# A two-layer hybrid block on one core: scan head rearranged, sums of squares spread by a ones matrix, routing on both token blocks at once, conditioning chunks reordered

## The chip, the cores and the metric

The kernel is written in Bass, with every engine's program and every wait on a semaphore by hand, and runs on 1 core of one Trainium2 chip. The metric is device microseconds (us) of one execution; a lower number is better. TensorE (PE) does the matrix products into PSUM, VectorE (DVE) and ScalarE (ACT) the work on rows, GpSimd (POOL) some products and one DMA queue, SyncE (SP) the other DMA queue.

## The reference

All arithmetic is fp32, with 256 latent and 256 context tokens, 1024 wide. Layer 0 is a gated convolution beside windowed attention, then a dense SwiGLU; layer 1 is a bidirectional scan, then the two best of eight experts.

```python
def rmsnorm(x, g):
    return x * lax.rsqrt(jnp.mean(x * x, -1, keepdims=True) + EPS) * g
def modulate(x, g, shift, scale):
    return rmsnorm(x, g) * (1 + scale) + shift
# per layer: shift, scale and gate from silu(c) @ ada_w + ada_b, six slices
x = x + g1 * mixer(modulate(x, norm1_g, sh1, sc1))
x = x + g2 * ffn(modulate(x, norm2_g, sh2, sc2))
# scan, per chunk of 128 tokens and group of heads
cb = einsum('bclgn,bcsgn->bcgls', cc, bc)
y_diag = einsum('bcgrls,bcsgrp->bclgrp', cb * lmat, xdt)
chunk_states = einsum('bclgn,bclgrp->bcgrpn', bc, xdt * decay_end)
state = state * dec + chunk_states                 # context first, then latent
y_off = einsum('bclgn,bcgrpn->bclgrp', cc, prev) * decay_in
# experts
top_v, top_i = lax.top_k(h @ router, 2)
out += gates[..., e:e+1] * swiglu(h, wg[e], wu[e], wd[e])
return rmsnorm(x, final_g)
```

## The kernel before

The latent stream stands with its channels on the partitions: `XT` is 8 tiles of 128 channels by 512 tokens, `HT` the normalized and modulated copy. Weights come in units of 1 MB; ScalarE rounds each to a high part and VectorE subtracts for the low part (`split`, `ahead(n)`, L1495 on VectorE and L1123 on ScalarE), and TensorE makes three products for each (L481 to L483). `ahead(n)` splits unit n + 2 into the pair of buffers that unit n has left.

The stages follow one another. **Conditioning**: four chunks of 2 MB give the first shift and scale; `ada_chunk` (L506) multiplies a chunk, `ada_rows` copies the row, `ada_fold` (L521) turns it. Between them stand the first sums of squares (`first_sums`, L469; `sums`, L460, elsewhere) and `spread_rms` (L476), which spreads 1/rms over the partitions by a product of ones with a diagonal. **Projections** into the scan: units `U_XBC` 0 to 11, two tiles each; `conv_tile` (L1538 to L1540, VectorE) makes the taps, ScalarE the Silu, `to_tokens` (L769) transposes tiles 0 to 19, and `token_copy` copies them out of PSUM banks 4 and 6.

**The scan** goes over four groups `g` of 8 heads. Its head, for g = 0: `seg` (L798) the segment sums, `exps` (L1286) their exponentials, `state_sums` (L811) six products of `BTOK` with the weighted inputs `XW` into banks 0 to 3, `chunk_products` (L820), `masked_products` (L1831), `decayed` (L1867), `states_out` (L1295) copies two states, `passed` multiplies them by their decay (L1841) and adds banks 2 and 3 (L1845); then `off` (L829), the product with the states, and `off_scaled` (L1878). GpSimd makes `XW` (`weighted`, L1432) and the inputs `XD` and `XS` (`stepped`, L1440 and L1443). `XW` and `XS` lie where the projections' input lay, so GpSimd waits for the last projection (`tile_done`, 2 * `U_SO`).

Then come the output projection, **norm 3** (`norm(3, L)`: reciprocal, diagonal, spreading, eight products on VectorE, `modulated` on ScalarE), the router (L929, one token block after the other), the ranking on VectorE block by block, and `gather(0, ...)` (L956) of the tokens of the first expert into slots, whose high and low copies ScalarE makes (`m_hs`). **The experts** take more than half the time: 8 of 42 units each, 7 buffers deep. At the end the results are transposed back, and the final norm is `sums(4, L)`, `spread_rms(4, L)` and eight products.

## Time and profile before

| | |
|---|---|
| runs, median of 3 | 2111.14 us (2110.17 to 2112.82) |
| profiled execution | 2109.99 us, its span 2108.2 us |
| busy, share of the span | PE 95%, DVE 71%, ACT 54%, POOL 5% |
| chain that ended last | PE 87%, DVE 6%, ACT 4%, waits for nothing shown 2%, DMA 1% |
| mean granted clock of TensorE | 0.96 |

The span is what the profiler saw between the first and the last instruction; 1.8 us of the execution's time lie around it. The share of a busy engine is a mean over stages with different limits, so each stage is read by itself. L numbers are lines of the kernel before.

### The profile page before, as it was taken

To read this page: it belongs to the slowest core of one execution; us is meant where nothing else is said; L and a number is where in the kernel's file an instruction comes from. 1 tells how busy PE (TensorE), PEld (TensorE's weight loads), DVE (VectorE), ACT (ScalarE), POOL (GpSimd) and SP (SyncE) were. 2 spreads that over 40 slices of the span, in tenths; PEclk is the share of its full clock that TensorE was granted. 3 is DMA by queue.
4 is the path that set the end of the run, shared out by engine and by line. 5 is a ranking of instruction groups with operands and counts; after the bars stand their busy time and mean duration, and the time that the engine had idled before them with its cause. 6 is when DMAs were issued, how large, how long until landed. Compare 5 with 4: busy or idle time off the path is not lost.

```text
span 2108.2 us, 25501 instructions
## 1 busy us (share of the span) xinstructions
PE 2001.5 (95%) x9672; PEld 1630.8 (77%) x9672; DVE 1498.3 (71%) x1515; ACT 1129.5 (54%) x1140; POOL 95.6 (5%) x133
## 2 busy tenths in 40 slices
PE   5999989999997999888889999999999999999997
PEld 3766778887786988756888888888888888888886
DVE  4776566733455356566458899898988989798986
ACT  3455252222124333433447777777777777777774
POOL 0000000000010000243000000000000000000000
PEclk9999999999998999988889999999999999999998
DMA  9432435522563413300159999999999999999992
GB/s 341 160 110 90 140 101 188 169 89 100 190 248 111 145 60 96 105 1 1 43 199 351 369 357 362 343 362 370 356 361 340 369 365 361 351 351 370 361 366 95
DMA packets 245243, 487.42 MB, mean 231 GB/s; under 512 B 9104, under 2 KB 86032, under 8 KB 245008
## 3 DMA queue, kind: packets, MB, share of 16 engines
q1 hardware_dynamic: 233616, 443.97, 59.3%
q0 software_dynamic: 11520, 41.95, 5.6%
q8 instruction: 76, 1.25, 0.2%
q14 instruction: 31, 0.25, 0.0%
HBM read 484.84 MB, written 1.05 MB: 230 GB/s over the span
## 4 chain that ended last, share of the span: by engine, by line
PE 87%; DVE 6%; ACT 4%; issue 2%; DMA 1%; SPq 0%; DVEq 0%; ACTq 0%
PE psum L481 26%; PE psum L482 25%; PE psum L483 25%; PE psum L986 1%; ACT dense_hi L1123 1%; PE psum L460 1%; PE psum L811 1%; PE psum L970 1%; PE psum L956 1%; DMA buffer<-xT 1%; ACT buffer L1108 1%; DVE dense_lo L1495 1%; ACT psum L1286 1%; DVE buffer L1510 1%; PE psum L850 0%
## 5 line engine op out<-in xcount | busy, mean ns | idle before, releaser
L2037 DVE TENSOR_TENSOR weight_lo<-buffer,weight_hi 128x2048 fp32r<-128x2048 f32 x336 | 768.0, 2290 | 116.0 <-ACT weight_hi L1363 115.2
L1363 ACT ACTIVATE weight_hi<-buffer 128x2048 fp32r<-128x2048 f32 x336 | 644.3, 1920 | 250.1 <-PE psum L483 250.1
L1495 DVE TENSOR_TENSOR dense_lo<-buffer,dense_hi 128x2048 fp32r<-128x2048 f32 x76 | 174.1, 2291 | 273.5 <-ACT dense_hi L1123 273.5
L481 PE MATMUL psum<-weight_hi,slots_hi 128*128 128x512 f32 x896 | 354.5, 396 | 1.6 <-issue 0.8
L483 PE MATMUL psum<-weight_hi,slots_lo 128*128 128x512 f32 x896 | 349.7, 390 | 0.0
L482 PE MATMUL psum<-weight_lo,slots_hi 128*128 128x512 f32 x896 | 348.8, 389 | 0.0
L481 PE MATMUL psum<-h_hi,dense_hi 128*128 128x512 f32 (+1 forms) x816 | 314.9, 386 | 19.3 <-DVE h_lo L1467 17.3
L482 PE MATMUL psum<-h_lo,dense_hi 128*128 128x512 f32 (+1 forms) x816 | 310.1, 380 | 0.0
L483 PE MATMUL psum<-h_hi,dense_lo 128*128 128x512 f32 (+1 forms) x816 | 307.3, 377 | 0.0
L1123 ACT ACTIVATE dense_hi<-buffer 128x2048 fp32r<-128x2048 f32 x76 | 145.2, 1911 | 285.5 <-PE psum L483 285.5
L481 PEld LDWEIGHTS psum<-h_hi,dense_hi 128*128 128x128 f32 x816 | 157.7, 193 | 55.9 <-issue 22.1
L481 PEld LDWEIGHTS psum<-weight_hi,slots_hi 128*128 128x128 f32 x896 | 168.3, 188 | 38.3 <-issue 2.6
L483 PEld LDWEIGHTS psum<-weight_hi,slots_lo 128*128 128x128 f32 x896 | 168.1, 188 | 36.0
L482 PEld LDWEIGHTS psum<-weight_lo,slots_hi 128*128 128x128 f32 x896 | 168.5, 188 | 33.2
L483 PEld LDWEIGHTS psum<-h_hi,dense_lo 128*128 128x128 f32 x816 | 157.6, 193 | 30.4
L482 PEld LDWEIGHTS psum<-h_lo,dense_hi 128*128 128x128 f32 x816 | 157.6, 193 | 26.9
L481 PE MATMUL psum<-weight_hi,hidden_hi 128*128 128x512 f32 x448 | 178.4, 398 | 0.0
L482 PE MATMUL psum<-weight_lo,hidden_hi 128*128 128x512 f32 x448 | 177.7, 397 | 0.0
L483 PE MATMUL psum<-weight_hi,hidden_lo 128*128 128x512 f32 x448 | 176.2, 393 | 0.0
L1510 DVE SCALAR_TENSOR_TENSOR buffer<-buffer,buffer 128x1024 f32<-128x1024 f32 x128 | 151.1, 1220 | 7.9 <-DMA buffer<-ada_rows 7.8
L483 PEld LDWEIGHTS psum<-weight_hi,hidden_lo 128*128 128x128 f32 x448 | 83.8, 187 | 21.3
L481 PEld LDWEIGHTS psum<-weight_hi,hidden_hi 128*128 128x128 f32 x448 | 84.2, 188 | 20.3
(279 smaller groups left out, 2317.4 us busy)
## 6 DMA issues: line engine op xcount, KB each, us to landing
buffer<-moe_w_gate SPq DMA_DIRECT2D x112, 1024.0 KB, 6.6
buffer<-moe_w_up SPq DMA_DIRECT2D x112, 1024.0 KB, 6.9
buffer<-moe_w_down SPq DMA_DIRECT2D x112, 1024.0 KB, 7.2
buffer<-ada_rows POOLq DMA_DIRECT2D x80, 512.0 KB, 4.6
buffer<-ssd_w_in SPq DMA_DIRECT2D x20, 1024.0 KB, 5.2
buffer<-ffn_w_gate SPq DMA_DIRECT2D x11, 1024.0 KB, 5.3
buffer<-ffn_w_up SPq DMA_DIRECT2D x11, 1024.0 KB, 5.2
buffer<-ab_w_in SPq DMA_DIRECT2D x9, 1024.0 KB, 5.2
```

Source lines behind the costliest of these rows:

```text
L460: last = pe.matmul(stats(b), HT[:, k, b * P:(b + 1) * P], ones[:, 0:1], start=k == 0, stop=k == KD - 1)
L481: pe.matmul(dst, wh, xh, start=start, stop=False)
L482: pe.matmul(dst, wh, xl, start=False, stop=False)
L483: return pe.matmul(dst, wl, xh, start=False, stop=stop)
L811: last = pe.matmul(psum[:, bank, :], BTOK[:, blk, g * SN:(g + 1) * SN], XW[:, xw, :], start=m == 0, stop=m == len(blks[bank]) - 1)
L956: last = pe.matmul(psum[:, bank, t * 2 * P:(t + 1) * 2 * P], (TOKH, TOKL)[part][:, b, k * P:(k + 1) * P], PM[b][:], start=b == 0, stop=b = ...
L970: last = pe.matmul(psum[:, 4 + n, :], SLT[:, b * P:(b + 1) * P], y[:, half * 512:(half + 1) * 512], start=i == 0, stop=i == 1)
L1123: act.activation(DWH[r][:].rearrange("p k n -> p (k n)"), DRAW[r], ACT.Copy).then_inc(hi_done, 1)
L1363: act.activation(WH[u % PAIRS][:], raw[u % RAWS], ACT.Copy).then_inc(m_hi, 1)
L1495: dve.tensor_tensor(DWL[r][:].rearrange(flat), DRAW[r], DWH[r][:].rearrange(flat).bitcast(F32), ALU.subtract).then_inc(lo_done, 1)
L1510: dve.scalar_tensor_tensor(junk, tile, 1.0, CB[:, s, :], ALU.mult, ALU.mult, accum_out=modf[:, bass.ds(2 * (r + 16) + s + 8 * base, 1)]).t ...
L2037: dve.tensor_tensor(WL[u % PAIRS][:], raw[u % RAWS], WH[u % PAIRS][:].bitcast(F32), ALU.subtract)\
```

## The change

On TensorE, `first_sums` moves behind chunk 1 and its fold, and `spread_rms` behind chunk 2. Tile 19 is transposed behind the last projection unit instead of ahead of it. The three waits ahead of the scan are replaced by waits for what each piece reads or overwrites, and `chunk_products(0)` moves to the front. On ScalarE and VectorE the split of unit `U_SO` + 1, which stood among the last tiles, moves behind the first state update. GpSimd's first six weighted inputs go to other places (`state_input`), so the first ten products wait for the row sums instead of the projections; `stepped` loses its third product to `skipped`. Norms 3 and 4 get `wide_sums` and `wide_root`, which leave the sum on all partitions, and a reciprocal over 128x256. Two of the eight tiles are modulated on VectorE. The router goes over both blocks for each k, and the ranking works on 128x2x8.

```diff
+        XW_FIRST = take(2, 512)
+        def state_input(g, n):
+            if g:
+                return XW[:, n, :]
+            return YO[:, n, :] if n < 4 else XW_FIRST[:, n - 4, :]
+            def wide_sums(i, ks):
+                for k in ks:
+                    pe.wait_ge(sq_ready, 8 * i + k + 1)
+                    last = pe.matmul(psum[:, 6, 0:L], ones, HT[:, k, 0:L], start=k == 0, stop=k == KD - 1)
...
+            ada_chunk(1)
+            ada_fold(1)
             first_sums()
-            ada_chunk(1)
+            ada_chunk(2)
             spread_rms(0, T)
-            ada_fold(1)
-            ada_chunk(2)
             ada_fold(2)
...
-                for tile in (2 * i - 2, 2 * i - 1):
-                    if 0 <= tile < 20:
+                for tile in ((2 * i - 2, 2 * i - 1) if i < 10 else (i + 8,)):
+                    if tile >= 0:
                         to_tokens(tile)
-            pe.wait_ge(conv_done, 24)
-            pe.wait_ge(xtr_done, 20)
-            pe.wait_ge(xbc_silu, 24)
...
+                    else:
+                        pe.wait_ge(conv_done, 21 + bank)
...
-            pe.wait_ge(sw_ready, 1)
+            chunk_products(0)
             pe.wait_ge(rows_ready, 1)
+            pe.wait_ge(xtr_done, 20)
             seg(0)
             state_sums(0, range(4))
-            chunk_products(0)
...
-            for b in range(LB):
-                for k in range(KD):
-                    pe.wait_ge(h_ready, 24 + k + 1)
...
+            for k in range(KD):
+                pe.wait_ge(*((h_ready, 24 + k + 1) if k < 6 else (ht_ready, k - 5)))
+                for b in range(LB):
...
-                if q == 0:
+                if q == 0 and not first:
                     pe.wait_ge(m_hs, 8 * n + 8)
...
+                            if first and u < 2:
+                                pe.wait_ge(m_hs, 8 * n + 5 + (4 * half + k) // 2)
...
             exps(0)
             states_out(0)
+            ahead(U_XBC + 11)
...
             pool.wait_ge(sw_ready, 1)
-            pool.wait_ge(xtr_done, 20)
+            pool.wait_ge(rows_ready, 1)
+            pool.wait_ge(xtr_done, 4)
...
+            for n in (2, 3, 4, 5, 0, 1):
+                weighted(0, n)
+            stepped(0, 0)
+            stepped(0, 1)
             pool.wait_ge(tile_done, 2 * U_SO)
+            skipped(0, 0)
+            skipped(0, 1)
+            pool.wait_ge(xtr_done, 20)
...
-                if tile % 2 == 0:
+                if tile % 2 == 0 and tile < 22:
                     ahead(U_XBC + tile // 2)
...
             passed(0)
+            ahead(U_XBC + 11)
...
-            norm(3, L)
+            dve.wait_ge(rms_ready, 4)
+            st.step(dve.reciprocal(RSTD[:, 0:L], RSTD[:, 0:L]))
+            for k in range(KD):
+                dve.tensor_tensor(HT[:, k, 0:L], RSTD[:, 0:L], XT[:, k, 0:L], ALU.mult).then_inc(hn_ready, 1)
```

At the start of the program TensorE has these rows before (`buffer_85` to `buffer_88` are the four chunks; L506 a chunk, L521 a fold, L469 the sums, L476 the spreading):

```order
L506 MATMUL psum<-buffer_85,buffer_53 32x512 x8
L521 MATMUL psum<-buffer_50,buffer_74 128x2 x4
L469 MATMUL psum<-buffer_50,buffer_52 128x1 x4
L506 MATMUL psum<-buffer_86,buffer_53 32x512 x8
L476 MATMUL psum<-buffer_56,buffer_50 128x128 x4
```

and these now (L521 a chunk, L536 a fold, L484 the sums, L491 the spreading):

```order
L521 MATMUL psum<-buffer_85,buffer_53 32x512 x8
L536 MATMUL psum<-buffer_50,buffer_74 128x2 x4
L521 MATMUL psum<-buffer_86,buffer_53 32x512 x8
L536 MATMUL psum<-buffer_50,buffer_74 128x2 x4
L484 MATMUL psum<-buffer_50,buffer_52 128x1 x4
L521 MATMUL psum<-buffer_87,buffer_53 32x512 x8
L491 MATMUL psum<-buffer_56,buffer_50 128x128 x4
```

The sums have moved behind the second chunk and its fold, the spreading behind the third chunk.

At the head of the scan TensorE has, before, behind the last projection (`dense_lo_65`), the segment sums, the state sums, the chunk products and the product with the states:

```order
L483 MATMUL psum<-h_hi,dense_lo_65 128x256
L798 MATMUL psum<-sum_rows,pick 128x2x128 x4
L811 MATMUL psum<-buffer_114,buffer_107 128x512 x6
L820 MATMUL psum<-buffer_109,buffer_108 128x128 x2
L829 MATMUL psum<-buffer_52,buffer_109 128x512 x4
```

and now (L784 transposes, L832 chunk products, L808 segment sums, L823 state sums, L841 the product with the states; `buffer_113` is `YO`, `buffer_127` `XW_FIRST`, `buffer_114` was `XW`):

```order
L498 MATMUL psum<-h_hi,dense_lo_65 128x256
L784 MATMUL psum<-buffer_50,buffer_108 128x128 x4
L832 MATMUL psum<-buffer_109,buffer_108 128x128 x2
L808 MATMUL psum<-sum_rows,pick 128x2x128 x4
L823 MATMUL psum<-buffer_113,buffer_107 128x512 x2
L823 MATMUL psum<-buffer_127,buffer_107 128x512 x2
L841 MATMUL psum<-buffer_52,buffer_109 128x512 x4
```

Half of the last transposes moved in, the chunk products moved ahead, and the state sums read other buffers (a third row of two, on `buffer_113` again, stands ahead of L841).

VectorE, at the same place, has before, from the split of `U_SO` + 1 (L1495) over the last tile's taps (L1538 to L1540) to the scaling (L1878):

```order
L1495 TENSOR_TENSOR dense_lo_65<-buffer_61,dense_hi_63 128x2048
L1538 TENSOR_SCALAR buffer_110<-psum,buffer_49 128x256
L1539 SCALAR_TENSOR_TENSOR buffer_110<-psum,buffer_49,buffer_110 128x255
L1540 SCALAR_TENSOR_TENSOR buffer_110<-psum,buffer_49,buffer_110 128x255
L1856 TENSOR_TENSOR psum<-psum,buffer_119 128x512 x2
L1831 TENSOR_TENSOR buffer_56<-psum,buffer_50 128x2x128 x2
L1867 TENSOR_TENSOR buffer_52<-psum,buffer_56 128x2x256 x2
L1841 TENSOR_TENSOR buffer_52<-buffer_52,buffer_122 128x512 x2
L1845 TENSOR_TENSOR buffer_52<-buffer_52,psum 128x512 x2
L1878 TENSOR_TENSOR buffer_113<-psum,buffer_122 128x512 x2
```

and now, from the last tile's taps (L1569 to L1571) on:

```order
L1569 TENSOR_SCALAR buffer_110<-psum,buffer_49 128x256
L1570 SCALAR_TENSOR_TENSOR buffer_110<-psum,buffer_49,buffer_110 128x255
L1571 SCALAR_TENSOR_TENSOR buffer_110<-psum,buffer_49,buffer_110 128x255
L1887 TENSOR_TENSOR psum<-psum,buffer_119 128x512 x2
L1862 TENSOR_TENSOR buffer_56<-psum,buffer_50 128x2x128 x2
L1898 TENSOR_TENSOR buffer_52<-psum,buffer_56 128x2x256 x2
L1872 TENSOR_TENSOR buffer_52<-buffer_52,buffer_122 128x512 x2
L1876 TENSOR_TENSOR buffer_52<-buffer_52,psum 128x512 x2
L1526 TENSOR_TENSOR dense_lo_65<-buffer_61,dense_hi_63 128x2048
L1909 TENSOR_TENSOR buffer_113<-psum,buffer_122 128x512 x2
```

The split moved from ahead of the last tile to between the state update and the scaling.

## Rows read from the trace of the kernel before

**Rows 1.** Table of stretches: per engine busy us (instructions), granted clock, DMA share, GB/s.

```profile
885.00:911.00 26.00, 13.41 (x32) 6.81 (x33) 12.17 (x16) 7.02 (x13) 18.54 (x16) 0.74 0.14 49
...
1105.70:1227.00 121.30, 121.29 (x543) 98.98 (x544) 104.62 (x59) 90.40 (x61) 0.00 (x0) 1.00 0.99 359
```

**Rows 2.** Timeline, TensorE, scan: start, duration us, line, names, [idle before <- what ended it].

```profile
891.43 1.19 PE L798 MATMUL psum<-sum_rows,pick 96*128 96x256 f32 x4 [6.55 <-DVE buffer L1540]
892.43 6.59 PE L811 MATMUL psum<-buffer,buffer 128*128 128x512 f32 x12
...
905.62 5.17 PE L829 MATMUL psum<-buffer,buffer 128*128 128x512 f32 x8 [6.15 <-DVE buffer L1845]
...
921.54 5.42 PE L811 MATMUL psum<-buffer,buffer 128*128 128x512 f32 x12
```

**Rows 3.** Timeline, VectorE, head of the scan.

```profile
886.92 2.33 DVE L1495 TENSOR_TENSOR dense_lo<-buffer,dense_hi 128x2048 fp32r<-128x2048 f32 x1 [2.65 <-ACT dense_hi L1123]
...
890.20 0.48 DVE L1540 SCALAR_TENSOR_TENSOR buffer<-psum,buffer,buffer 128x255 f32<-128x255 f32 x1
...
899.50 0.76 DVE L1831 TENSOR_TENSOR buffer<-psum,buffer 128x256 f32<-128x256 f32 x2 [5.96 <-PE psum L820]
...
901.50 2.65 DVE L1841 TENSOR_TENSOR buffer<-buffer,buffer 128x512 f32<-128x512 f32 x2
...
924.32 0.69 DVE L1841 TENSOR_TENSOR buffer<-buffer,buffer 128x512 f32<-128x512 f32 x1 [1.87 <-ACT buffer L1295]
```

**Rows 4.** Timeline, ScalarE, head of the scan: exponentials and a state copy.

```profile
892.98 2.15 ACT L1286 ACTIVATE psum<-psum,buffer 128x128 f32<-128x128 f32 x8 [0.45 <-DVE psum L1856]
895.63 0.60 ACT L1295 ACTIVATE buffer<-psum 128x512 f32<-128x512 f32 x1 [0.51 <-PE psum L811]
```

**Rows 5.** Timeline, GpSimd, head of the scan.

```profile
885.07 8.09 POOL L1432 TENSOR_TENSOR buffer<-buffer,buffer 128x512 f32<-128x512 f32 x6 [233.38 <-PE psum L483]
...
895.11 1.04 POOL L1443 TENSOR_TENSOR buffer<-buffer,buffer 128x512 f32<-128x512 f32 x1
```

**Rows 6.** Timeline, VectorE, projections: the last cast of the row sums, a split.

```profile
820.29 0.42 DVE L1818 CAST sum_rows<-buffer 32x512 fp32r<-32x512 f32 x1
...
825.66 2.29 DVE L1495 TENSOR_TENSOR dense_lo<-buffer,dense_hi 128x2048 fp32r<-128x2048 f32 x1 [2.60 <-ACT dense_hi L1123]
```

**Rows 7.** Timeline, start, all engines; last, the four chunks' times from issue to landing.

```profile
2.82 15.99 SPq L382 DMA_DIRECT2D buffer<-ada_first  x3
...
24.04 1.87 PE L469 MATMUL psum<-buffer,buffer 128*128 128x1 f32 x8 [5.89 <-DVE buffer L1550]
...
25.83 3.64 PE L506 MATMUL psum<-buffer,buffer 128*32 128x512 f32 x16
...
29.40 2.08 PE L476 MATMUL psum<-buffer,buffer 128*128 128x128 f32 x8
...
31.52 4.88 DVE L1555 TENSOR_TENSOR buffer<-psum,buffer 128x512 f32<-128x512 f32 x8 [4.19 <-PE psum L476]
...
40.02 0.83 DVE L1565 TENSOR_SCALAR buffer<-buffer,buffer,buffer 128x256 f32<-128x256 f32 x2
...
DMA to landing us min/median/max: 10.1/19.8/19.9
```

**Rows 8.** Timeline, VectorE, step sizes ahead of the scan: a wide reciprocal.

```profile
746.47 1.75 DVE L1758 RECIPROCAL buffer<-buffer 128x256 f32<-128x256 f32 x1
```

**Rows 9.** Timeline, TensorE, from norm 3 to the first expert.

```profile
1081.19 0.71 PE L476 MATMUL psum<-buffer,buffer 128*128 128x128 f32 x4 [0.87 <-DVE buffer L1475]
1083.11 7.45 PE L929 MATMUL psum<-buffer,buffer 128*128 128x8 f32 x32 [1.21 <-ACT buffer L1108]
...
1095.29 0.59 PE L940 MATMUL psum<-buffer,buffer 128*128 128x8 f32 x2 [1.23 <-DVE buffer L1973]
...
1105.71 0.51 PE L481 MATMUL psum<-weight_hi,slots_hi 128*128 128x512 f32 x1 [0.73 <-ACT slots_lo L1354]
```

**Rows 10.** Timeline, TensorE, final norm: the narrow sums of squares.

```profile
2096.49 3.72 PE L460 MATMUL psum<-buffer,buffer 128*128 128x1 f32 x32
```

More of the change, by code:

```diff
@@ L810, in state_sums @@
                         pe.wait_ge(xw_ready, 6 * g + turn)
-                        last = pe.matmul(psum[:, bank, :], BTOK[:, blk, g * SN:(g + 1) * SN], XW[:, xw, :],
+                        last = pe.matmul(psum[:, bank, :], BTOK[:, blk, g * SN:(g + 1) * SN], state_input(g, xw),
                                          start=m == 0, stop=m == len(blks[bank]) - 1)
@@ L920, in _ @@
                 if i >= 5:
-                    sums(3, L, (range(0, 2), range(2, 4), range(4, 6))[i - 5])
-            sums(3, L, range(6, 8))
-            spread_rms(3, L)
-            for b in range(LB):
-                for k in range(KD):
-                    pe.wait_ge(h_ready, 24 + k + 1)
-                    last = pe.matmul(psum[:, 7, b * NE:(b + 1) * NE], HT[:, k, b * P:(b + 1) * P],
+                    wide_sums(3, (range(0, 2), range(2, 4), range(4, 6))[i - 5])
+            wide_sums(3, range(6, 8))
+            for k in range(KD):
+                pe.wait_ge(*((h_ready, 24 + k + 1) if k < 6 else (ht_ready, k - 5)))
+                for b in range(LB):
+                    last = pe.matmul(psum[:, 5 + 2 * b, 0:NE], HT[:, k, b * P:(b + 1) * P],
                                      small("router")[:, k * NE:(k + 1) * NE], start=k == 0, stop=k == KD - 1)
@@ L1067, in _ @@
                 last.then_inc(back_ready, 1)
-            sums(4, L, range(KD))
-            spread_rms(4, L)
+            wide_sums(4, range(KD))
         @block.scalar
@@ L1093, in root, with wide_root @@
                                bias=const("eps")).then_inc(rms_ready, 1)
+            def wide_root(i):
+                act.wait_ge(ss_ready, i + 1)
+                act.activation(RSTD[:, 0:L], psum[:, 6, 0:L], ACT.Sqrt, scale=1.0 / D, bias=const("eps"))\
+                   .then_inc(rms_ready, 1)
             def high(i, k):
@@ L1103, in modulated @@
                 act.wait_ge(mod_ready, (1, 2, 4, 4)[i])
-                for k in range(KD):
+                for k in range(KD if i < 3 else 6):
                     act.wait_ge(hn_ready, 8 * i + k + 1)
@@ L1265, in _ @@
                 act.activation(dst[:, 0:n], CV[:, tile % 2, 0:n], ACT.Silu, bias=bias).then_inc(xbc_silu, 1)
-                if tile % 2 == 0:
+                if tile == 22:
+                    token_copy(19)
+                elif tile % 2 == 0:
                     ahead(U_XBC + tile // 2)
@@ L1336, in _ @@
                         square(3, L, so_added, k + 1, k)
-            root(3, L)
+            wide_root(3)
             modulated(3, L)
@@ L1405, in _ @@
                 square(4, L, moe_added, k + 1, k)
-            root(4, L)
+            wide_root(4)
         @block.gpsimd
@@ L1952, in _ @@
                         residual(1, 0, 2 * j + t, psum[:, 2 * (j % 2) + t, :], 1).then_inc(so_added, 1)
-            norm(3, L)
+            dve.wait_ge(rms_ready, 4)
+            st.step(dve.reciprocal(RSTD[:, 0:L], RSTD[:, 0:L]))
+            for k in range(KD):
+                dve.tensor_tensor(HT[:, k, 0:L], RSTD[:, 0:L], XT[:, k, 0:L], ALU.mult).then_inc(hn_ready, 1)
+            dve.wait_ge(hn_ready, 32)
+            for k in (6, 7):
+                dve.tensor_scalar(HT[:, k, 0:L], HT[:, k, 0:L], GAIN[:, 3, k, 0:1], MOD[:, 1, 24 + k, 0:1],
+                                  ALU.mult, ALU.add).then_inc(ht_ready, 1)
             st.inc(dve.memset(ASG, 0.0))
+            st.step(dve.memset(GATE, 1.0))
+            st.inc(dve.memset(GATE[:, 1, 0:1], 0.0))
             st.inc(dve.memset(POS, 0.0))
@@ L1960, in _ @@
             dve.wait_ge(lg_raw, 1)
[L1961 to L1974 removed]
+            st.step(dve.tensor_copy(LG, psum[:, 5:8:2, 0:NE]))
+            flat = lambda ap: ap.rearrange("p b e -> p (b e)")
+            m0, m1, eq, cs, l2 = (RSC[:, i:i + 2, :] for i in (0, 12, 14, 5, 5))
+            sel0, sel1 = RSC[:, 3:5, :], RSC[:, 7:9, :]
+            for m, l, sel in ((m0, LG, sel0), (m1, l2, sel1)):
+                for b in range(LB):
+                    last = dve.max(m[:, b, :], l[:, b, :])
+                    if b == 0:
+                        st.inc(last)
+                st.step(last)
+                st.step(dve.tensor_tensor(eq, l, m[:, :, 0:1].broadcast_to([P, LB, NE]), ALU.is_equal))
+                st.step(dve.tensor_tensor_scan(flat(cs), flat(GATE), flat(eq), 0.0, ALU.mult, ALU.add))
+                st.step(dve.scalar_tensor_tensor(flat(sel), flat(cs), 1.0, flat(eq), ALU.is_equal, ALU.mult))
+                if sel is sel0:
+                    st.step(dve.scalar_tensor_tensor(flat(l2), flat(sel), -3.0e38, flat(LG), ALU.mult, ALU.add))
+            dve.tensor_tensor(ASG[:, :, 0:NE], sel0, sel1, ALU.add).then_inc(asg_ready, 1)
+            dve.tensor_tensor(RSC[:, 10, 0:LB], m1[:, :, 0], m0[:, :, 0], ALU.subtract).then_inc(topk_d, 1)
+            dve.wait_ge(asg_ready, 1)
             for n in range(4):
@@ L2084, in _ @@
                 residual(1, 1, k, psum[:, k // 2, (k % 2) * L:(k % 2 + 1) * L], 1).then_inc(moe_added, 1)
[L2085 to L2086 removed]
+            dve.wait_ge(rms_ready, 5)
+            st.step(dve.reciprocal(RSTD[:, 0:L], RSTD[:, 0:L]))
             for k in range(KD):
                 dve.wait_ge(moe_added, k + 1)
[L2089 removed]
+                dve.scalar_tensor_tensor(HT[:, k, 0:L], XT[:, k, 0:L], small("final_g")[:, k:k + 1], RSTD[:, 0:L],
                                          ALU.mult, ALU.mult).then_inc(out_ready, 1)
```

54 lines of the change are left out of this document (19 added, 35 removed).

## Prediction

> **What bounds the kernel now.** I read the table of stretches first [rows 1]. In an expert's stretch (1105.7 to 1227) TensorE is busy 121.29 of 121.30 us at the full granted clock, so nothing is to be had there and a stage that ends earlier shifts all behind it. The head of the scan (885 to 911) is the other kind: TensorE works 13.4 of 26 us at a granted clock of 0.74. The timeline of TensorE there [rows 2] shows two idle stretches, 6.55 us up to 891.43 and 6.15 us up to 905.62, with the first segment products and the state sums between. The last projection ended at 891.43 - 6.55 = 884.9.
>
> What ends them stands on VectorE [rows 3]. The first ends with the last tap of the last convolution tile (890.20 + 0.48). Ahead of that tile VectorE waited 2.65 us for ScalarE and split a weight unit, 2.33 us, that is needed only after the scan. The second ends with the state update: the causal mask (899.50) waited 5.96 us for the chunk products, which TensorE issues behind all state sums; then come the masking, two decay products (2.65 us, although one such product takes 0.69 us at 924.32) and the add. ScalarE's part is 2.15 us of exponentials and 0.60 us per state copy [rows 4]. GpSimd begins its first six products only at 885.07 and takes 8.09 us for them [rows 5].
>
> **Head of the scan, the large term.** In the changed kernel the split of unit U_SO+1 stands behind the state update on both engines, the chunk products ahead of the state sums, and the first ten products of GpSimd start when the row sums are cast. From 884.9 on: the taps of the last tile, three of 0.48 us, end at 886.4; tile 19's transposes, which move behind the last unit, cost what they cost ahead of it; their copy (0.60 by the state copy, same size) opens the second bank at 885.6, and the chunk products lie under it. Segment products 1.19 us [rows 2], to 886.8. State sums: 5.42 us for the twelve passes at 921.54, against 6.59 at 892.43, where they waited for GpSimd and began at the low clock. TensorE has just worked through the projections, so I take 5.42: to 892.2 instead of 899.0. Meanwhile ScalarE: before, it was ready for the exponentials 1.85 us after the last tap (892.98 - 0.45 - 890.68), now at 888.25; 2.15 us of them and two copies end at 891.6. VectorE has masked the chunk products long before, multiplies by 891.6 + 0.7 (GpSimd's four products of group 1 began at 885.6 and are nearly over), and adds in two steps of 0.65 us, the last after the last bank: 893.6. So the product with the states (905.62 before) starts at 893.6, a **gain of 12.0 us**, and the scan behind it follows the same code. Bounds: the idle time left ahead of that product is 893.6 - 892.2 = 1.4 us; if TensorE keeps 2.4 GHz through it, eight passes take 3.6 us (8 x 5.42 / 12) instead of 5.17, a gain of 13.5. If the state sums run at 1.2 GHz, twelve passes take twice 5.42, and 6.6 us is left of the gain.
>
> **GpSimd beside the projections.** Ten products now run from 820.7, where the casts end [rows 6]. At about 1.04 us each they pass the weight split at 825.66 (2.29 us), on which the next tile waits. What a meeting costs is shown at 901.50: two products that read two SBUF operands took 2.65 instead of 1.38 us while GpSimd ran, and GpSimd's six took 8.09 instead of 6.2 with a split among them. One product of GpSimd at most stands ahead of a split: 0 to 1.04 us, I take 0.3. The Trainium skill (SBUF — State Buffer, "SBUF: two separate sides") says that VectorE with two SBUF inputs and a GpSimd operation that reads SBUF take an exclusive lock, and the later one blocks until the first is done; the rows at 901.50 and 885.07 agree with it. By that rule alone the split could lose the whole product in flight, which makes the sum 0.7 us worse; what reads PSUM, as the taps do, would lose nothing.
>
> **Conditioning chunks.** Before, the sums of squares stood at 24.04 (1.87 us) ahead of chunk 1 (25.83, 3.64 us), then the spreading (29.40, 2.08 us) [rows 7]. Now chunk 1 and its fold stand first. Chunk 1 lands at 2.82 + 19.8 = 22.6 us, so it saves 3.2 us of waiting, but the sums of squares, ready at 24.04, now wait for it: chunk 1 to 26.3, its copy to 26.95, the fold (eight short passes as the sums, so 1.87) to 28.8, sums to 30.7, chunk 2 to 34.3 at the low clock or 32.5 at the high, spreading 2.08 to 36.4 or 34.6, VectorE's eight normalizing products (4.88) to 41.3 or 39.5. The modulation that began at 40.02 follows 0.4 us of bias and gains later: 39.9 to 41.7. With the spreading at the high clock, too, it would be 1.0 us less. I take **+1.2 us** (-1.0 to +1.7): the remaining folds and chunk 3 lie under the normalizing products, which take over as the last to end.
>
> **Norm 3, routing, final norm.** A ones matrix gives the sum on all partitions: it saves the diagonal and the spreading, but the reciprocal is now over 128x256. Its price stands in the trace, 1.75 us for that very form [rows 8]. From the last sum to the end of the spreading it was 1.6 us (a wait of 0.87 before 1081.19, and 0.71 [rows 9]); now a root of some 0.4 us (under the 0.60 of a copy twice as wide) plus 1.75 plus 0.1 of latencies: **+0.6 us**. Eight wide sums cost two passes over 256 columns each, one of 512 in all, 0.45 us: 3.6 us, against 3.72 for the narrow ones at the end [rows 10]; nothing. The router is a row of 16 matmuls in 32 passes, 7.45 us, and TensorE is its limit, so the loop turned inside out and two of eight tiles given to VectorE save nothing. Then VectorE's ranking ran from the router's end, 1090.56, to 1095.29, 4.7 us; both blocks at once need about half. But TensorE transposes until 1094.06, so of the 2.4 us only the idle 1.23 counts. The first expert's wait for all eight slot copies, 0.73 us, goes, as each copy is waited for alone and the weights are split in time. Routing in all: 0.6 - 1.2 - 0.7 = **-1.3 us** (+0.6 to -2.5). The final norm has the same edit: **+0.6 us**.
>
> **Sum.** 1.2 + 0.3 - 12.0 - 1.3 + 0.6 = -11.2 us. The profiled execution took 2109.99 us (span 2108.20), so 2098.8; the median of the runs, 2111.14, is 1.15 us above it, and half of that gives my forecast of **2099.5 us**.
>
> **Rivals.**
> - *The head gives half.* The state sums, or the product behind them, run at 1.2 GHz, or a wait that I took as hidden (the copies of the states behind the exponentials) ends last. For it: the clock was 0.74 in this stretch. Against: what made it fall were the idle stretches that go. Gain 6.6 instead of 12.0: 2104.9.
> - *The small things go well.* Chunk 2 and the spreading run at 2.4 GHz and the whole routing saving counts: 2.2 us less in the start, 1.2 less in routing, 1.5 by the fast state product: 2094.6.
> - *No gain.* The split of U_SO+1, the copies or GpSimd's lock hold TensorE as long as before, elsewhere: 2110. Against it: none of these lies between 893.6 and the first outputs for more than 2.3 us.
> - *Slower, by the clock in the scan.* The scan from 911 to 1036 is full of short waits. If the shifted order left TensorE at 1.2 GHz there, each microsecond of work would take two; the 12 us gained are gone with 12 us more of work at that level, and from 16 us on the kernel is slower than 2115. Scans in which 20 of 125 us more are at half speed: 2119. Against: behind the head the order of every engine is the same, and its waits with it.
>
> **How the numbers follow.** 0.2% of the time, 4.2 us, is about what a measurement of this kernel can tell from no change. Chances: forecast 0.70 (2096.5 to 2102.5), the head gives half 0.13, small things go well 0.08, no gain 0.05, slower 0.04. All but the last two are faster by over 4.2 us: faster 0.91, same 0.05, slower 0.04. The range for 8 in 10 reaches from 2095.5 to 2104.5.
>
> **What would show it.** In the changed profile, TensorE's idle time in the head (12.7 us) should be about 2 us, in pieces; the state sums should take 5.4 us without waiting for GpSimd; the state product should begin 8 to 9 us after the last projection instead of 20.7. The taps of the last tile should follow those of the one before with less than 0.5 us between. GpSimd should be at work around 821 to 833, and one split there be longer than 2.29. The 128x256 reciprocals should stand at 1.75 us twice more, the modulation at the start later than 40.02, the router still at 7.4 us. The forecast is wrong if the state sums start late or slow, or if a start at the low clock costs more than 1.7 us.

## The result, and the profile after

The changed kernel takes **2092.89 us** (2090.96 to 2094.37, five runs) against 2110.17 us (2104.25 to 2112.82) for the kernel before on the same chip: a ratio of 0.9916, 95% interval 0.9897 to 0.9936. Two further sets of runs gave 0.9924 (0.9898 to 0.9949) and 0.9917 (0.9901 to 0.9934). The gain is some 17 us; I had forecast 11.6, and a range whose lower end is 2095.5. The prediction was wrong: the gain was larger than it said. Of all executions on record, two lie far off and are in no ratio: 6683.74 us with the chunk products behind (below), and 2276.51 us among those of the kernel before in the same set.

The profiled execution has a span of 2089.1 us, 19.1 less than before. The table of stretches, with the columns of [rows 1], shows the head of the scan first, then routing, then an expert.

```profile
880.00:893.20 13.20, 10.99 (x39) 5.72 (x38) 10.85 (x18) 7.84 (x15) 6.04 (x6) 1.00 0.17 55
...
1067.80:1088.10 20.30, 18.74 (x90) 18.67 (x91) 15.97 (x50) 13.39 (x21) 0.00 (x0) 0.52 0.35 123
1088.10:1209.00 120.90, 120.90 (x543) 98.79 (x542) 104.91 (x59) 90.96 (x63) 0.00 (x0) 1.00 0.99 362
```

The head is now 13.2 us at the full granted clock, where [rows 1] had 26 us at 0.74. Routing runs at 0.52, so nearly all of it at 1.2 GHz. The expert is what it was.

TensorE in the head: start, duration, line, names, and in brackets the idle time before and what ended it. The last projection ended at 880.16.

```profile
880.44 0.61 PE L832 MATMUL psum<-buffer,buffer 128*128 128x128 f32 x4
881.38 0.71 PE L808 MATMUL psum<-sum_rows,pick 96*128 96x256 f32 x4 [0.33 <-ACT buffer L1271]
881.92 5.31 PE L823 MATMUL psum<-buffer,buffer 128*128 128x512 f32 x12
889.12 3.67 PE L841 MATMUL psum<-buffer,buffer 128*128 128x512 f32 x8 [1.88 <-DVE buffer L1876]
```

These answer to [rows 2]. The idle time is 2.2 us in two pieces instead of 12.7, the state sums (L823) wait for nobody, and the state product (L841) starts 9.0 us after the last projection instead of 20.7, at 2.4 GHz (3.67 us instead of 5.17).

VectorE and GpSimd in the same place, against [rows 3, 5]. GpSimd's first ten products now stand beside the projections.

```profile
881.24 0.48 DVE L1571 SCALAR_TENSOR_TENSOR buffer<-psum,buffer,buffer 128x255 f32<-128x255 f32 x1
...
883.10 0.74 DVE L1862 TENSOR_TENSOR buffer<-psum,buffer 128x256 f32<-128x256 f32 x2
...
886.37 1.28 DVE L1872 TENSOR_TENSOR buffer<-buffer,buffer 128x512 f32<-128x512 f32 x2
887.69 1.29 DVE L1876 TENSOR_TENSOR buffer<-buffer,psum 128x512 f32<-128x512 f32 x2
```

```profile
816.57 8.10 POOL L1454 TENSOR_TENSOR buffer<-buffer,buffer 128x512 f32<-128x512 f32 x6 [167.17 <-DVE sum_rows L1849]
824.63 4.05 POOL L1460 TENSOR_TENSOR buffer<-buffer,buffer 128x512 f32<-128x512 f32 x4
```

```profile
821.37 2.39 DVE L1526 TENSOR_TENSOR dense_lo<-buffer,dense_hi 128x2048 fp32r<-128x2048 f32 x1 [2.60 <-ACT dense_hi L1141]
```

The mask (L1862) no longer waits 5.96 us, the two decay products (L1872) take 1.28 instead of 2.65, and the split that runs beside GpSimd is longer than its 2.29 of [rows 6] by 0.10 us only.

The start, against [rows 7]: TensorE, then VectorE's first modulation.

```profile
26.04 1.05 PE L536 MATMUL psum<-buffer,buffer 128*128 128x2 f32 x8 [0.72 <-ACT buffer L1093]
26.95 1.03 PE L484 MATMUL psum<-buffer,buffer 128*128 128x1 f32 x8
27.91 2.43 PE L521 MATMUL psum<-buffer,buffer 128*32 128x512 f32 x16
30.27 2.08 PE L491 MATMUL psum<-buffer,buffer 128*128 128x128 f32 x8
```

```profile
37.61 0.73 DVE L1596 TENSOR_SCALAR buffer<-buffer,buffer,buffer 128x256 f32<-128x256 f32 x2
```

I had priced the fold and the sums at 1.87 and chunk 2 at 3.64, the longer of the two durations that such passes have (a fold takes 1.87 or 1.05 us, a chunk 3.64 or 1.92). Here they took 1.05, 1.03 and 2.43. That the clock makes the difference is read from these durations alone: the table gives a granted clock of 1.00 for 24 to 31.2 us in the trace of before, where chunk 1 took 3.64.

Routing and the final norm, TensorE and VectorE, against [rows 9, 10]. First the transposes and the first gathering product of the kernel before, then the changed kernel:

```profile
1090.41 3.65 PE L936 MATMUL psum<-buffer,buffer 128*128 128x128 f32 x16
...
1099.14 0.55 PE L956 MATMUL psum<-one_hot_first,tokens_hi 128*128 128x256 f32 x1 [1.54 <-DVE one_hot_second L2004]
```

```profile
1067.85 6.99 PE L940 MATMUL psum<-buffer,buffer 128*128 128x8 f32 x32 [3.50 <-ACT buffer L1126]
1074.70 3.65 PE L947 MATMUL psum<-buffer,buffer 128*128 128x128 f32 x16
1078.14 0.43 PE L951 MATMUL psum<-buffer,buffer 128*128 128x8 f32 x2
...
1081.80 0.55 PE L967 MATMUL psum<-one_hot_first,tokens_hi 128*128 128x256 f32 x1 [1.51 <-DVE one_hot_second L2049]
```

```profile
2077.33 3.62 PE L476 MATMUL psum<-buffer,buffer 128*128 128x256 f32 x16
```

```profile
2081.49 1.75 DVE L2131 RECIPROCAL buffer<-buffer 128x256 f32<-128x256 f32 x1 [2.99 <-ACT buffer L1110]
2083.28 3.25 DVE L2134 SCALAR_TENSOR_TENSOR buffer<-buffer,buffer,buffer 128x256 f32<-128x256 f32 x8
```

The products behind the ranking (L951) follow the transposes without a wait; before, L940 waited 1.23 us. The wide sums of the final norm (16 passes with the ones matrix, 256 columns each) take about as long as the narrow ones (32 passes, one column each) did in the profile of before: 3.62 and 3.72.

### The profile page after: what moved, and what is told of

The parts are those of the page before. It is cut to its first block, busy times and chain, and to the rows that moved or that the text cites. A ratio compares the mean times of both kernels' runs of the same rounds, so it can differ in the third digit from the quotient of the medians.

```text
span 2089.1 us, 25418 instructions
## 1 busy us (share of the span) xinstructions
PE 1991.0 (95%) x9632; PEld 1622.9 (78%) x9632; DVE 1499.1 (72%) x1506; ACT 1128.6 (54%) x1138; POOL 95.3 (5%) x133
## 3 DMA queue, kind: packets, MB, share of 16 engines
HBM read 484.84 MB, written 1.05 MB: 233 GB/s over the span
## 4 chain that ended last, share of the span: by engine, by line
PE 87%; DVE 5%; ACT 4%; issue 2%; DMA 1%; SPq 0%; DVEq 0%; ACTq 0%
PE psum L496 26%; PE psum L497 25%; PE psum L498 25%; PE psum L997 1%; ACT dense_hi L1141 1%; DMA buffer<-ada_first 1%; PE psum L967 1%; ACT psum L1306 1%; ACT buffer L1126 1%; DVE dense_lo L1526 1%; PE psum L981 1%; PE psum L467 1%; PE psum L823 1%; DVE buffer L1541 1%; PE psum L862 1%
```

## Experiments

In the profiles no single edit accounts for the extra 6 us: the places where the clock is low differ between the two traces, above all in the projections. So I took the change apart and put each part on the kernel before, alone and in pairs. "Start" is the order of the conditioning chunks, "head" all that concerns the scan's head, GpSimd and the moved split, "norms" the rest (wide sums, routing, final norm).

**One part alone, and one part left out.** The edits are whole pieces of the diff above.

> The kernel before with the new order of the conditioning chunks alone (chunk 1 and its fold ahead of the sums of squares, the spreading behind chunk 2, ScalarE's rows of chunk 1 ahead of the root). By the prediction this costs 1.2 us, the layer's first product moves from 45.09 to about 46.3, and the time is 2111.3 if the kernel before is at 2110.2. By what the two traces show (TensorE already at the high clock in fold 1, the sums and chunk 2) it gains 1.3 to 2.5 us: first product at 42.6 to 43.8, the modulation at 37.6 to 38.8 instead of 40.0, fold 1 and the sums near 1.05 us each; time 2107.7 to 2108.9. A third theory: all of the 2.5 us were an earlier landing of the first transfers, and with the same landing as before the first product stands at 44.5 to 45.5, no gain.

> The kernel before with the new head of the scan alone (the ten early products of GpSimd, the chunk products ahead of the state sums, the last split behind the state update, tile 19's transposes behind the last unit). By the prediction -11.7 us: the state product 8 to 9 us after the last projection, time 2098.5. By the two traces the head itself gains 13.1 us up to the first lowered states (the state product runs at the high clock), and the scan behind it gives some 2 us back, so -11 at the last output projection, 2099. If GpSimd's early products are what made the projections 2 us shorter, the last projection ends at about 882.9 instead of 884.9, as the start is the old one; if that was where the low-clock stretches fall, it ends between 883 and 887, with the shift in steps at a few places where the clock changes, not at the splits from 816 to 833.

> The kernel before with the wide sums of norm 3 and of the final norm and the routing of both token blocks at once, and nothing else. By the prediction -1.3 us in routing and +0.6 us in the final norm, -0.7 in all: 2109.5. By the two traces -1.6 in routing (from the last output unit to the first expert) and +0.2 in the final norm, -1.4: 2108.8. A rival: the 1.6 us were the place at which the clock rose, and with the old times ahead of it the routing takes as long as before; then the time is 2110 to 2111.

> The changed kernel with the old order of the conditioning chunks. By the prediction 1.2 us faster than the changed kernel: 2091.7. By the two traces 1.3 to 2.5 us slower: 2094.2 to 2095.4, the first product at 45.1 unless the transfers land earlier. If the start acts above all by where it sets the low-clock stretches of the projections, the difference is larger than its own 2.5 us or of the other sign, and shows between 600 and 885 in the trace.

> The changed kernel with the old head of the scan (start, norms and routing are the new ones). If the terms add, 3.5 us under the kernel before: 2107; the head's part is then worth 14 us beside the others, of which 2 come from no term of the prediction. If the start gains its 1.9 us of the trace once the rest follows, 2105.5. By the prediction 2110.5 (+1.2 and -0.7).

> The changed kernel with the old norm 3, routing and final norm (start and head are the new ones). If the terms add, 12.0 us under the kernel before: 2098.5 to 2099; routing takes 27 to 28 us from the last output unit to the first expert and the end 24 to 26. If the missing 2 us belong to the head beside a later start, 2096.5 to 2097. By the prediction 2100.0.

> The changed kernel unaltered, for a second profile and more times beside the others: 2091 to 2095. If the extra 6 us over the prediction are a chance of the first session, it comes nearer to 2098; if they are in the edits, routing again takes 24.4 to 25.6 us from the last output unit to the first expert and the end 22.4 to 24.3, while the projections and the scan move by some us either way with the places of the low clock.

| kernel | start | head | norms | median us | ratio to before (95%) | us from the ratio |
|---|---|---|---|---|---|---|
| start alone | new | | | 2110.34 | 1.0004 (0.9993 to 1.0014) | +0.8 |
| head alone | | new | | 2098.25 | 0.9942 (0.9928 to 0.9956) | -12.2 |
| norms alone | | | new | 2106.79 | 0.9979 (0.9969 to 0.9989) | -4.4 |
| old norms | new | new | | 2096.83 | 0.9943 (0.9926 to 0.9961) | -12.0 |
| old start | | new | new | 2093.86 | 0.9920 (0.9904 to 0.9936) | -16.9 |
| old head | new | | new | 2106.77 | 0.9986 (0.9973 to 0.9999) | -3.0 |
| changed, again | new | new | new | 2093.74 | 0.9924 (0.9898 to 0.9949) | -16.0 |

The last column is the ratio less 1, times 2110. The parts add: 0.8 - 12.2 - 4.4 = -15.8, within what the intervals leave of the three -16.0 to -17.7 for the whole. The head is worth 12.2 alone, and 12.5 where it joins the norms (16.9 - 4.4): close to the 11.7 predicted with GpSimd's term. Left out of the whole it is worth more, 13.0 to 14.7 (16.0 to 17.7, less 3.0). **The norms are worth 4.4 (2.3 to 6.5)**, not 0.7, 4.7 where they join the head (16.9 - 12.2), and 4.0 to 5.7 where they are left out. The start is not told from zero. What the two traces had suggested of it, a gain of 1.3 to 2.5, did not come through: with the old order the first product of the layer stood between 43.2 and 45.1 in six profiles, with the new one between 42.4 and 46.2 in fourteen: 44.3 and 43.8 on average.

Where do the norms gain? Over the profiles of all kernels, the stretch from the last output unit to the first expert is 27.1 to 28.2 us in the six with the old norm 3 and routing and 23.8 to 25.6 in the twelve with the new one (two kernels with extra matmuls in this stretch, described below, are left out): 27.3 and 25.1 on average, **2.2 us less** where I had 1.3. In pieces, on average: norm 3 takes 0.7 more, the router 0.6 less, the way from the transposes to the gathering 1.8 less, the gathering and the first expert's wait 0.6 less. The stretch from the last expert product to the end of the span is 22.4 to 26.0 with the old final norm (five) and 22.4 to 24.3 with the new (twelve): 24.3 and 23.1 on average, **1.2 us less** where I had 0.6 more. The two together make 3.4 of the 4.4; no run takes norm 3, the router and the ranking apart. TensorE in the end of the kernel with the start alone, then with the norms alone:

```profile
2094.26 2.88 PE L1065 MATMUL psum<-buffer,buffer 128*128 128x128 f32 x16 [3.02 <-DVE buffer L2081]
2096.92 6.83 PE L460 MATMUL psum<-buffer,buffer 128*128 128x1 f32 x32
2104.62 1.22 PE L476 MATMUL psum<-buffer,buffer 128*128 128x128 f32 x4 [0.87 <-DVE buffer L1475]
```

```profile
2085.07 3.68 PE L1074 MATMUL psum<-buffer,buffer 128*128 128x128 f32 x16 [3.21 <-DVE buffer L2108]
2088.54 4.47 PE L469 MATMUL psum<-buffer,buffer 128*128 128x256 f32 x16
```

And the table of stretches over the sums of these two kernels; the granted clock is the third number from the end.

```profile
2096.90:2103.70 6.80, 6.80 (x34) 6.76 (x32) 1.28 (x4) 3.01 (x6) 0.00 (x0) 0.50 0.01 2
```

```profile
2088.50:2093.00 4.50, 4.50 (x18) 3.49 (x16) 1.16 (x3) 2.85 (x5) 0.00 (x0) 0.81 0.00 0
```

The 32 narrow passes take 6.83 us at 1.2 GHz, not the 3.72 of [rows 10]. That happened in three of five profiles with the old final norm; the profile that I read was one of the others. The 16 wide ones took 4.47 at a granted clock of 0.81, and never more than 4.79 in thirteen profiles; none of these shows them at 1.2 GHz throughout. From the first sum to the first scaled output it is 5.86 us (narrow, high clock), 8.96 (narrow, low), 5.95 (wide, high), 6.80 (wide, 0.81). At the high clock the two forms cost the same. At the low one the narrow form loses 3.1 against itself; what the wide form would lose there is not shown.

**The final norm by its times.** The wide final norm, with its reciprocal over 128x256, on the kernel before, and the old one on the changed kernel, in the same runs as the changed kernel once more:

```diff
-            sums(4, L, range(KD))
-            spread_rms(4, L)
+            wide_sums(4, range(KD))
...
-            root(4, L)
+            wide_root(4)
```

> The kernel before with the wide sums and the reciprocal on all partitions in the final norm alone. The prediction's term: 0.6 us slower, from 32 narrow passes in 3.72 us. The new theory: those 32 passes take 3.72 us only where TensorE happens to be at the high clock, and 6.8 us at the low one (as in two later profiles with the old norm), whereas 16 wide passes take 3.6 to 4.5 us; so the edit gains some 1.7 us on average, the stretch from the last expert product to the end of the span is 22.4 to 24.3 us instead of 23.9 to 26.0, and the whole kernel is 1 to 2 us faster. If the sums are not where the norms' gain comes from, the stretch stays at 24 to 26.

> The changed kernel with the final norm of before (narrow sums, diagonal, spreading). If the narrow sums meet the low clock in most executions, 1 to 2 us slower than the changed kernel, 2094.5 to 2096, the stretch from the last expert product to the end 24 to 26 us. By the prediction's term 0.6 us faster, 2093, the stretch 21.8 to 22.4 where the changed kernel has 22.4.

> The changed kernel once more, as the measure for the others of this call: 2092 to 2095; head and scan 125 to 127 us, routing 24.4 to 25.6, the end 22.4 to 24.3.

The first gave 0.9993 (0.9977 to 1.0010), 2111.04 us. The second gave 2092.95 us, 0.9917 (0.9902 to 0.9932), the changed kernel 2092.95 us, 0.9917 (0.9901 to 0.9934). So by times the final norm is worth nothing that these runs can tell, in either direction, though 1 to 2 us would fit into their intervals; its 1.2 us rest on the profiles alone and on a level that changes from one execution to the next. The gain of the norms that the times do show is then mostly that of norm 3 and routing.

**Is it the idle stretch that brings the low clock?** Matmuls whose result nobody reads, put where TensorE waits: 13 ahead of the last transposes in the kernel before, then the same with 13 ahead of the router and 5 ahead of the gathering in the changed one. The first lines show those ahead of the router.

```diff
+            for _ in range(13):
+                pe.matmul(psum[:, 4, 0:P], ones, ones, start=True, stop=True)
             for k in range(KD):
...
+            for _ in range(13):
+                pe.matmul(psum[:, 3, :], TOKH[:, 0, 0:P], TOKH[:, 0, 0:512], start=True, stop=True)
             pe.wait_ge(acc_done, 1)
```

> The kernel before with 13 more matmuls of 512 columns, whose result nobody reads, in TensorE's idle stretch of 3 us ahead of the last transposes; the narrow sums of the final norm stay. If the narrow sums are slow because TensorE falls to the low clock in that stretch, they take 3.7 us every time, the stretch from the last expert product to the end is 22.9 to 23.9 us, and the kernel is 1 to 2 us faster although it does more work. If the level there is set by something else than what TensorE does just before, the sums are at 3.7 in some and 6.8 in others and the time is that of the kernel before.

> The changed kernel with matmuls whose result nobody reads in three idle stretches of TensorE: 13 ahead of the router (3.5 us idle), 5 ahead of the gathering (1.5 us), 13 ahead of the last transposes (2.9 us). If the idle stretches are what brings the low clock, the 20 us at the low clock from the router to the first expert go: router 4 to 5 us instead of 7.0, transposes 1.9 instead of 3.65, gathering 3.6 to 4.5 instead of 6.5, and the kernel takes 4 to 7 us less than the changed one, 2086 to 2089. If the level does not follow what TensorE does there, no gain, 2093, or a loss of up to 1 us where the extra matmuls hold up the next.

TensorE at the end of the kernel before with the extra matmuls (L1062), and at the router of the changed kernel with them (L938, L1059):

```profile
2089.57 3.27 PE L1062 MATMUL psum<-tokens_hi 128*128 128x512 f32 x13 [1.36 <-issue]
2092.68 1.91 PE L1067 MATMUL psum<-buffer,buffer 128*128 128x128 f32 x16
2094.42 3.63 PE L460 MATMUL psum<-buffer,buffer 128*128 128x1 f32 x32
2099.14 1.12 PE L476 MATMUL psum<-buffer,buffer 128*128 128x128 f32 x4 [1.08 <-DVE buffer L1477]
```

```profile
1063.32 3.06 PE L938 MATMUL psum<-buffer 128*128 128x128 f32 x26
1066.99 5.03 PE L942 MATMUL psum<-buffer,buffer 128*128 128x8 f32 x32 [0.60 <-ACT buffer L1132]
1071.87 3.65 PE L949 MATMUL psum<-buffer,buffer 128*128 128x128 f32 x16
...
1077.31 2.48 PE L1059 MATMUL psum<-buffer 128*128 128x128 f32 x10
1079.45 0.56 PE L969 MATMUL psum<-one_hot_first,tokens_hi 128*128 128x256 f32 x1
```

The kernel before does more work and takes 2108.12 us, 0.9982 (0.9967 to 0.9996): the transposes take 1.91 us, the narrow sums 3.63. In all 17 profiles without extra matmuls there, the transposes take 2.5 to 3.7 us. In the changed kernel the router falls from 6.99 to 5.03 us, but the transposes behind it still take 3.65 us, and the five matmuls ahead of the gathering only held it up. The time is 2089.93 us, 0.9899 (0.9863 to 0.9934), where I had expected 2086 to 2089; all four executions lie below all six of the changed kernel in the same set (2091.74 to 2100.49). So what TensorE does just before does set the level of the last transposes. But an idle gap is not all that the level falls behind: from 1067.0 to 1069.5 the router's granted clock is 1.00, from 1069.5 to 1072.0 it is 0.53, and TensorE is busy for all of both stretches. What in the router brings it down is not shown. The Trainium skill (TensorE: Matmul & The Clock Gate, "Part 1: The HAM clock gate") says that the array's clock follows how busy TensorE has recently been. The 1.91 us of the last transposes agree; the fall within the router can't be read from the profile's busy time. The same section says that the same kernel meets different numbers of slow matmuls from run to run; the 3.62, 4.79 and 3.63 us of the 16 wide passes in three profiles of the changed kernel agree.

**The parts of the head.** Each undone on the changed kernel: the split back ahead of the last tile, the chunk products back behind the state sums, GpSimd's ten products held until the projections are done.

```diff
 # split back (VectorE; likewise ScalarE, and both lines behind the state update go)
-                if tile % 2 == 0 and tile < 22:
+                if tile % 2 == 0:
...
 # chunk products behind
-            chunk_products(0)
...
             state_sums(0, range(4))
+            chunk_products(0)
...
 # GpSimd late
+            pool.wait_ge(tile_done, 2 * U_SO)
             for n in (2, 3, 4, 5, 0, 1):
                 weighted(0, n)
...
-            pool.wait_ge(tile_done, 2 * U_SO)
```

> The changed kernel with the split of the first output unit back ahead of the last convolution tile, on ScalarE and on VectorE. By the prediction's reading it held the last tile by a wait of 2.65 us and its own 2.33 us, so the state product stands 13 to 14 us after the last projection instead of 9.1 and the kernel takes 4 to 5 us more, about 2098. A rival: ScalarE is early now (its copies of the tokens have moved too), the wait does not come back and only the 2.3 us do: 2096. If the split is hidden under the state sums either way, no change, 2093.5.

> The changed kernel with the chunk products behind the state sums again. By the prediction's reading VectorE's mask, masked products, decay products and state update then start when the chunk products are out, at 888 instead of 884, and the state product moves by 4 to 5.5 us: 2097.5 to 2099. A rival: VectorE waits for the state copies of ScalarE anyway and the mask fits beside them, then 1 to 2 us, 2095.

> The changed kernel with GpSimd's first ten products held until the last projection's tiles are done, as before. Six of them took 8.09 us, so the last state sums can start only at 888 instead of 884 (counted as in the changed kernel's trace), and VectorE's decay products meet them: 2 to 4 us more, 2095.5 to 2097.5. Beside the projections nothing should change, as the weight split there was not lengthened; a gain there of up to 1 us is the prediction's 0.3 us term at its bound. If the three parts (split, chunk products, GpSimd) hold one another, each alone costs more than a third of the 12 us and the three together sum to more than 12.

The lines that decide: VectorE and TensorE of the first, of the second, and of the third with its GpSimd.

```profile
884.30 2.29 DVE L1526 TENSOR_TENSOR dense_lo<-buffer,dense_hi 128x2048 fp32r<-128x2048 f32 x1 [2.38 <-ACT dense_hi L1141]
```

```profile
895.41 2.05 PE L841 MATMUL psum<-buffer,buffer 128*128 128x512 f32 x2 [4.67 <-DVE buffer L1876]
```

```profile
883.20 0.76 DVE L1862 TENSOR_TENSOR buffer<-psum,buffer 128x256 f32<-128x256 f32 x2 [4.53 <-PE psum L832]
```

```profile
887.95 3.42 PE L841 MATMUL psum<-buffer,buffer 128*128 128x512 f32 x4 [4.78 <-DVE buffer L1876]
```

```profile
885.30 3.02 DVE L1872 TENSOR_TENSOR buffer<-buffer,buffer 128x512 f32<-128x512 f32 x2
...
889.56 2.81 DVE L1526 TENSOR_TENSOR dense_lo<-buffer,dense_hi 128x2048 fp32r<-128x2048 f32 x1
```

```profile
889.79 4.61 PE L841 MATMUL psum<-buffer,buffer 128*128 128x512 f32 x5 [3.22 <-DVE buffer L1876]
```

```profile
879.28 6.04 POOL L1454 TENSOR_TENSOR buffer<-buffer,buffer 128x512 f32<-128x512 f32 x6 [234.21 <-PE psum L498]
```

With the split back, VectorE waits 2.38 us for ScalarE and splits for 2.29 again, and the state product stands 13.4 us after the last projection (which ended at 882.0) instead of 9.0: 4.4 us of the head. With the chunk products behind, the mask waits 4.53 us again: 12.3 us after the last projection (875.7), 3.3 of the head. With GpSimd late the decay products take 3.02 instead of 1.28: 10.7 us (879.1), 1.7 of the head. (In a second profile it is 11.7 us, but there the state sums begin 1.4 us later, as they do in two kernels with the whole new head, where it is 10.2.) Together that is 9.4 of the 11.7 by which the change shortened this stretch, not more than 12 as I had expected; no run undoes two of them, so how they cover one another is not shown. The times are 2097.46 us (0.9935, 0.9911 to 0.9960), 2103.57 (0.9952, 0.9924 to 0.9980) and 2100.58 us (0.9942, 0.9917 to 0.9966). Each of these intervals meets the changed kernel's (0.9897 to 0.9936), so the price of each part rests on the profiles.

The last two medians lie 10 and 7 us above the changed kernel's, more than the head explains. A second profile of each:

> The same as the kernel with the chunk products behind the state sums, for a second profile. If the 10 us are in the head and the scan, an execution of about 2104 us shows 132 to 136 us from the last projection to the first output unit; if they are in the projections, 840 us or more there against 833 in the first profile, which was of an execution of 2086 us.

> The same as the kernel with GpSimd late, for a second profile. If its 7 us are in the head and the scan, an execution of about 2100 us shows 131 to 134 us from the last projection to the first output unit, with more of the scan at the low clock; if they are in the projections, 840 us or more there.

These executions took 2092.88 and 2091.94 us, with 128.3 and 128.8 us from the last projection to the first output unit (changed kernel: 125.4 to 126.7) and 833.3 and 833.4 in the projections. So neither shows where the longer executions spend their time. Why most executions of these two took longer, up to 2106 us (and 6683.74 in one), stays open.

**One more version.** The changed kernel with the final norm of before and the 13 matmuls at two places, ahead of the router and ahead of the last transposes:

> The changed kernel with the final norm of before (narrow sums, diagonal, spreading), and matmuls whose result nobody reads ahead of the router (13) and ahead of the last transposes (13). From the stretches: routing 23.3 us or a little less (5 idle-filling matmuls ahead of the gathering, which held it up by 0.5 us, are left out) instead of 25.4, the end 22.1 instead of 22.4 to 24.3; the time is 3 to 4 us under the changed kernel's, 2089 to 2090. If the narrow sums at the end still meet the low clock, the end takes 24 to 25 us and the time is 2091 to 2092.

It takes 2089.86 us (2088.53 to 2091.23), 0.9892 (0.9837 to 0.9947): as expected, about 3 us under the changed kernel; the stretch to the first expert is 22.6 us, that at the end 22.0. Its interval holds the changed kernel's ratios, but three of its four executions lie below all 17 of the changed kernel (2090.44 to 2100.49). From the kernel with all three gaps filled (2089.93) the runs can't tell it.

## Why the prediction missed

- *Head of the scan, -12.0:* the mechanism held, and the size within what the runs can tell: 12.2 alone, 13.0 to 14.7 left out. Idle time 2.2 us, state sums 5.31, state product 9.0 us after the last projection. The sum had the state product at 5.17 us and named 2.4 GHz as a bound; the profile took that bound (3.67 us), the profile of the head alone did not (5.37). The trace that the forecast was read from was also the best of the six with the old head: there the state product began 20.7 us after the last projection, in the other five 22.0 to 22.6. And the scan behind it was taken to stay the same: from the state product to the first output unit it is 116.0 us before and 116.4 after, but 123.2 in the profile of the head alone.
- *GpSimd beside the projections, +0.3:* a split did become longer, by 0.10 us; the rest was paid by GpSimd, whose six products took 8.10 us there and 6.04 where VectorE reads PSUM (GpSimd late). Beside GpSimd in that kernel a split took 2.81, so it is not always GpSimd that pays. The 3.02 us of the decay products there agree with the exclusive lock that the Trainium skill (SBUF — State Buffer, "SBUF: two separate sides") describes. No run times this term alone; it is part of the 12.2.
- *Conditioning chunks, +1.2:* the longer durations were taken for passes that took the shorter ones, and chunk 1 began at 21.68, 0.9 us ahead of the 22.6 assumed. The modulation stood at 37.61, not behind 40.02. By times it is +0.8 (-1.5 to +3.0) alone, which holds both the forecast and no change.
- *Norm 3, routing, final norm, -0.7:* **the step that failed.** The term was too small: it measured -4.4 (-2.3 to -6.5). Two of its parts show why in the profiles. First, routing gained 2.2 us instead of 1.3. The router was put at nothing, since "TensorE is its limit", and it fell from 7.45 to 6.99 us at the same granted clock, 0.50 in both (1083.2 to 1090.4 before, 1067.9 to 1074.6 after), so the passes alone were not its limit; whether the order or the two tiles on VectorE did it is not shown. The ranking was worth 1.6 and not 1.2: from the end of the transposes to the gathering it is 5.1 us before (1094.06 to 1099.14) and 3.45 after (1078.35 to 1081.80). Norm 3 itself (0.7 more, forecast 0.6) and the wait of the first expert, which went as forecast, were right. Second, the final norm was put at +0.6 and shows 1.2 us less. "Eight wide sums ... 3.6 us, against 3.72 for the narrow ones at the end; nothing" is true at the high clock only, and +0.6 took the spreading's 0.71 us from norm 3, where at the end it takes 1.22. This second part the times neither confirm nor exclude, and 1.0 of the 4.4 stands in no stretch that was read.
- *The sum:* forecast -11.2, measured -15.8 by the parts and -16.0 to -17.7 as a whole. Of the 4.8 to 6.5 us that were missing, 3.7 are the norms, 0.5 the head with GpSimd's term (12.2, not 11.7) and 0.4 the start (0.8, not 1.2). The remaining 0.2 to 1.9 lie within the intervals.

The rival "small things go well", with 0.08, was nearest at 2094.6. The fast state product that it named stood in the profile, and routing gained 2.2 of the 2.5 us that it had; but the 2.2 us that it had in the start do not show in the times, and it did not name the final norm's sums. That its number came so near is in part luck.

## What to carry to other kernels

A duration in a trace holds for the clock of that row. A short stretch behind an idle gap of TensorE can run at either level from one execution to the next (the same 16 passes took 3.62 us in one profile of the changed kernel and 4.79 in another), so an edit there is priced at both. A row during which an engine is busy does not show that the engine is its limit: the router's 32 passes got 0.46 us shorter at the same clock. Where a change has several small parts, time them alone and left out: the sum tells more than one pair of traces.

## What was not expected of the hardware

The same kernel's runs lie some 11 us apart (2105.09 to 2115.93 in 23 runs of the kernel before), and its projections differ by some us from profile to profile (833 to 842 over all kernels). The idle time of TensorE there is nearly the same, 36 to 38 us, but the same matmuls keep it busy for 795 us in one and 804 in another, which fits stretches at 1.2 GHz that fall in other places. And 3.3 us of matmuls that compute nothing, in a gap of 3 us, made the kernel before 3.8 us faster (0.8 to 7.0); of this the profiles show 1.8 at the end (23.9 to 22.1). The clock can also fall where TensorE shows no idle time, as within the router.
